# Softmax probabilities scaled on VectorE before they are transposed, in place of inverse sums spread over output rows on TensorE

## The edit

VectorE multiplies both heads' probabilities of a unit in place by their inverse sums, one tensor-scalar operation of 128x512 for each head. The transposes wait for these. The two products that spread the inverse sums over rows, the copy of their result and the semaphore `pn_e` go, and the evacuation of a unit's output is a plain copy.

```diff
             def turned(u):
-                pe.wait_ge(s["ex"], on("ex") + u + 1)
+                pe.wait_ge(s["pn"], on("pn") + u + 1)
...
             def values(u):
-                pe.wait_ge(s["pn"], on("pn") + u + 1)
                 if u >= 2:
                     pe.wait_ge(s["o_b"], on("o_b") + u - 1)
...
                 bank = A_BANK[u % 2]
-                for i in range(2):
-                    mm(bank[HD * i:HD * i + HD, P:2 * P], p_inv[u % 2][:, i:i + 1].broadcast_to([P, HD]), ident,
-                       start=True, stop=True)
                 pe.wait_ge(s["pt_e"], on("pt_e") + u + 1)
...
             def unit_out(u):
                 pair, b = divmod(u, NB)
                 dve.wait_ge(s["pv"], on("pv") + u + 1)
-                bank = A_BANK[u % 2]
-                V.tensor_copy(n_sb[u % 2], bank[:, P:2 * P]).then_inc(s["pn_e"], 1)
-                dve.wait_ge(s["pn_e"], on("pn_e") + u + 1)
-                TT(aq[pair][:, P * b:P * b + P], bank[:, 0:P], n_sb[u % 2], ALU.mult).then_inc(s["o_b"], 1)
+                V.tensor_copy(aq[pair][:, P * b:P * b + P], A_BANK[u % 2][:, 0:P]).then_inc(s["o_b"], 1)
...
                 dve.wait_ge(s["ex"], on("ex") + u + 1)
-                if u >= 2:
-                    dve.wait_ge(s["pv"], on("pv") + u - 1)
-                V.reciprocal(p_inv[u % 2], p_sum[u % 2]).then_inc(s["pn"], 1)
+                link(V.reciprocal(p_inv[u % 2], p_sum[u % 2]))
+                for i in range(2):
+                    p = p_sb[u % 2][:, i, :]
+                    ins = TS(p, p, p_inv[u % 2][:, i:i + 1], None, ALU.mult)
+                ins.then_inc(s["pn"], 1)
```

More of the change, by code:

```diff
@@ L282, in trunk @@
             qk="PE: attention scores", mx="DVE: row maxima",
-            ex="ACT: probabilities", pn="DVE: inverse sums of a unit", pt="PE: probabilities transposed",
-            pt_e="ACT: transposed probabilities evacuated", pv="PE: attention output of a unit, inverse sums by row",
-            pn_e="DVE: inverse sums by row evacuated", o_b="DVE: o_b of a unit", u5="u stored, loaded by chunk, then S5 chunk matrix loaded",
+            ex="ACT: probabilities", pn="DVE: probabilities of a unit times their inverse sums", pt="PE: probabilities transposed",
+            pt_e="ACT: transposed probabilities evacuated", pv="PE: attention output of a unit",
+            o_b="DVE: o_b of a unit", u5="u stored, loaded by chunk, then S5 chunk matrix loaded",
             ang="Pool: S5 angles, denominators",
@@ L313, in trunk @@
             kv_e=4, r_ln=5, r_rs=5, ho_s=2, ex=16, ho_r=3, pt_e=16, bt_e=4, ke=8, y5_e=1, gx=4, h2_a=4,
-            rlT_e=4, rms2=1, gx2=1, sx=1, ev_d=13, dve=161, lb=3, h_k=4, q_silu=4, h_c=4, head=4, r_y=5, hs_m=4,
-            r_done=5, state=4, mx=16, pn=16, o_a=2, pn_e=16, o_b=16, res=16, bt_v=4, xr=8, z=4,
+            rlT_e=4, rms2=1, gx2=1, sx=1, ev_d=13, dve=177, lb=3, h_k=4, q_silu=4, h_c=4, head=4, r_y=5, hs_m=4,
+            r_done=5, state=4, mx=16, pn=16, o_a=2, o_b=16, res=16, bt_v=4, xr=8, z=4,
             kdiag=1, xs=1, y5_v=1, ge=2, z5=2, o_c=2, h2_d=4, kept=4, sel=2, gs=1, dest=2, moe=10, h=4, pool=154,
@@ L450, in trunk @@
         S_BANK, T_BANK, A_BANK = (0, 2), 4, (pb[6], pb[7])
-        n_sb = [ring[:, 1, 3584 + P * i:3712 + P * i] for i in range(2)]
         def sync_program(sp, layer):
```

## What the kernel has to compute

```python
def attend(q_blk):
    s = jnp.einsum('bkgqd,bksd->bkgqs', q_blk, kh) * scale   # 8 query heads, 2 kv heads, 512 keys
    p = jax.nn.softmax(s, axis=-1)
    return jnp.einsum('bkgqs,bksd->bkgqd', p, vh)
o = lax.map(attend, qb)                                      # blocks of 128 queries
```

## The kernel as it stood

| what | value |
|---|---|
| median of 3 runs | 1585.46 us (1584.69 to 1585.79) |
| the profiled execution's own time | 1585.26 us |
| its span in the profile | 1583.4 us |
| PE busy | 1530.6 us, 97% |
| DVE busy | 621.3 us, 39% |
| ACT busy | 425.2 us, 27% |
| POOL busy | 377.4 us, 24% |
| DMA, mean over the span | 297 GB/s |

### Its profile

The page is one execution under the profiler, slowest core; times in us unless marked ns, Lnnn a source line. Parts: engine busy times, 40 slices in busy tenths (PEclk is TensorE's granted clock), DMA queues, the critical chain, the costliest instruction groups (busy, mean ns, idle before and its releaser), DMA issues.

```text
span 1583.4 us, 20219 instructions
## 1 busy us (share of the span) xinstructions
PE 1530.6 (97%) x8156; PEld 785.9 (50%) x8156; DVE 621.3 (39%) x1244; ACT 425.2 (27%) x762; POOL 377.4 (24%) x432
## 2 busy tenths in 40 slices
PE   8999999999999999998999999999999999999986
PEld 4655566555444444443347546655554444444432
DVE  2697546462122212311427965474522122123114
ACT  3654641211111111111235547403111111111102
POOL 4671790000000000000265637600000000000003
PEclk9999999999999999999999999999999999999999
DMA  9300403959999999999950003059699999999997
GB/s 394 145 0 14 147 1 89 426 220 424 427 426 428 426 428 426 428 425 429 363 247 1 1 29 132 1 175 409 240 426 427 425 427 426 428 427 428 427 426 305
DMA packets 58546, 470.02 MB, mean 297 GB/s; under 512 B 19481, under 2 KB 19609, under 8 KB 30258
## 3 DMA queue, kind: packets, MB, share of 16 engines
q1 hardware_dynamic: 51202, 452.37, 68.9%
q0 software_dynamic: 7104, 16.24, 2.7%
q10 hardware_dynamic: 144, 0.07, 0.0%
HBM read 447.69 MB, written 26.74 MB: 300 GB/s over the span
## 4 chain that ended last, share of the span: by engine, by line
PE 82%; DMA 9%; DVE 6%; ACT 2%; issue 1%; POOL 0%; SPq 0%; POOLq 0%; DVEq 0%; ACTq 0%
PE bank L1029 24%; PE bank L1068 12%; PE bank L670 10%; PE bank L1019 9%; PE bank L801 7%; DMA ring<-wu 5%; DMA ring<-wd 2%; PE bank L745 2%; PE bank L732 2%; PE bank L662 2%; PE bank L762 2%; PE bank L1006 1%; PE bank L1053 1%; PE bank L656 1%; PE bank L878 1%
## 5 line engine op out<-in xcount | busy, mean ns | idle before, releaser
L2266 POOL DMA_INDIRECT expert_rows<-raw_qd,store_rows x60 | 58.8, 980 | 1002.5 <-ACT raw_qd L1470 944.3
L1029 PE MATMUL bank<-ring,hbuf 128*64 128x512 f32 x640 | 281.2, 593 | 6.8 <-DMA ring<-wu 6.8
L1030 PE MATMUL bank<-ring,hbuf 128*64 128x512 f32 x640 | 281.4, 593 | 0.0
L2018 DVE COPY raw_qd<-bank 128x256 f32<-128x256 f32 x64 | 27.2, 424 | 642.0 <-PE bank L1053 642.0
L670 PE MATMUL bank<-hbuf,ring 128*128 128x512 f32 x480 | 210.1, 595 | 0.6 <-DVE hbuf L1533 0.6
L1029 PEld LDWEIGHTS bank<-ring,hbuf 128*64 128x64 f32 x640 | 86.8, 137 | 185.4 <-issue 185.1
L1029 PE MATMUL bank<-raw_qd,hbuf 128*64 128x512 f32 x372 | 163.7, 592 | 3.6 <-DMA hbuf<-wu 3.6
L1068 PE MATMUL bank<-ring,raw_qd 128*64 128x512 f32 x352 | 160.4, 598 | 5.7 <-DVE raw_qd L2018 3.1
L1070 PE MATMUL bank<-ring,raw_qd 128*64 128x512 f32 x352 | 160.5, 598 | 0.0
L1019 PE MATMUL bank<-raw_qd,x 128*128 128x192 f32 x896 | 159.5, 332 | 0.0
L1463 ACT ACTIVATE raw_qd<-bank 64x512 f32<-64x512 f32 x64 | 37.8, 590 | 416.7 <-PE bank L1030 416.7
(11 more groups left out here) (401 smaller groups left out, 2247.2 us busy)
## 6 DMA issues: line engine op xcount, KB each, us to landing
ring<-wg SPq DMA_DIRECT2D x38, 2048.0 KB, 19.2
ring<-wd SPq DMA_DIRECT2D x38, 2048.0 KB, 19.8
ring<-wu SPq DMA_DIRECT2D x34, 2048.0 KB, 22.2
ninth_slot<-wd SPq DMA_DIRECT2D x20, 2048.0 KB, 20.2
raw_qd<-wg SPq DMA_DIRECT2D x18, 2048.0 KB, 19.7
hbuf<-wu SPq DMA_DIRECT2D x18, 2048.0 KB, 23.3
ring<-w_in SPq DMA_DIRECT2D x6, 2048.0 KB, 19.4
raw_qd<-wg SPq DMA_DIRECT2D x6, 1792.0 KB, 12.5
```

Source lines behind the costliest of these rows:

```text
L1029: mm(pb[2 + par][0:CAP, :], tokens[:, k, :], gates[k], start=(k == 0), stop=(k == KT - 1))
L1030: last = mm(pb[2 + par][CAP:P, :], tokens[:, k, :], ups[k], start=(k == 0), stop=(k == KT - 1))
L2266: G.indirect_dma_start(out=half_rows, out_offset=bass.IndirectOffsetOnAxis(ap=store_i[:, e:e + 1], axis=0), in_=y_sb[e % 2], in_offset=Non ...
```

## Timing with the edit

The kernel now needs 4.0% more time.

The changed kernel takes 1650.33 us (median of 4, 1649.65 to 1651.42), the kernel before 1585.62 us in the same comparison. The ratio is 1.0402, with a 95% interval of 1.0388 to 1.0417. The profiled execution has a span of 1648.6 us against 1583.4.

A forecast was written before the change was run, and what follows sets the result against it. TensorE was taken to pace the attention at 3.33 us a unit, GpSimd's tables to bound S5's start. S5 inputs 3.4 us later in each layer, 6 to 7 us in all, gave 1591.5 us, 1580 to 1602 at 8 in 10.

The forecast's parts named there:

- The sign: Whole kernel: slower by over 0.2% at 0.67, within 0.2% at 0.13, faster by over 0.2% at 0.2.
- GpSimd would be the one that is hurt, by 9 us a layer, and S5 would wait for its tables: S5 tables beside attention: 30 VectorE operations x 0.49 x 0.6 is 9 us; tables end near 241 us, inputs start 3.4 later.
- the sum: The prediction's reckoning per layer: GpSimd loses 9 us, then 2.3 us from tables' end to S5 inputs, starting about 243.3 us.
- The multiplications would take 0.49 us each and VectorE would stay below TensorE's pace: Attention unit: VectorE gets two 0.49 us operations, loses about 0.3 us, stays below the 3.33 us period except beside first HGRN norms.
- Taking the products away would leave TensorE some 3 us earlier at the end of each attention, after 0.1 to 0.2 us a unit given back: Attention: 0.37 us of products off each unit, 5.9 us a layer; waiting for ScalarE's evacuation returns 0.1 to 0.2 a unit.
- The S5 stage would cap any gain, since its tables end 2.85 us before they are used: S5 entry: last table ends 232.24 us, VectorE evacuates at 235.09, so even unhurt GpSimd caps the gain near 3 to 5 us.

## Looking back

### Why the prediction was wrong

The sign was right, but by another way than the one forecast, and the size was not right: 6 us of loss were forecast and 64.7 came, and the measured 1650.3 us lies far above the range of 1580 to 1602. The main cause: VectorE's new in-place multiplications read and write SBUF, and beside GpSimd's long two-source instructions such a multiplication ended only when the one that ran had ended. While GpSimd built the S5 tables in instructions of 3.9 to 4.4 us, the multiplications took about 2.5 to 4.5 us instead of 0.49, twelve of 32 in each layer, and an attention unit took 7.95 us (8.9 beside the longer instructions) instead of 3.33, six of 16 in each layer. Multiplying by 1.0 in the same place, on the otherwise untouched kernel before, gave 1655.4 us, so these instructions alone make a loss of that size.

The Trainium skill, in "SBUF — State Buffer", section "SBUF: two separate sides", says that VectorE in a two-port mode and GpSimd share a port pair under "an exclusive lock, not a bandwidth split", held for the whole instruction. The traces agree: cutting GpSimd's instructions from 2048 or 2304 elements to 256 or 288 left it as busy (53.0 of 54 us, against 52.9) and brought the longest multiplication from 4.53 to 0.96 us. One row differs: a multiplication of 0.49 us ran wholly inside a GpSimd tensor-scalar of 1.53 us. The Trainium skill's "VectorE: DVE Perf Modes", section "Why PSUM operands drop a tier", says that a PSUM operand rules the two-port mode out. With the source in PSUM, all 64 multiplications took 740 to 752 ns, those beside GpSimd instructions of full length too, and none waited.

- *GpSimd would be the one that is hurt, by 9 us a layer, and S5 would wait for its tables.* This is the step that failed: the wait fell on VectorE, to which the sum gave none. In the trace of the kernel before I had seen one GpSimd product lose 0.21 us where a tensor-scalar of VectorE overlapped its start, scaled that loss by the overlap, and gave it all to GpSimd. In that row the VectorE instruction had started 0.13 us ahead of GpSimd's. While it builds the tables GpSimd pauses for 0.1 us at most between instructions, so VectorE nearly always comes second and waits. The first layer's tables ended only 1.06 us later, and VectorE lost 102.2 - 64 x 0.486 = 71 us over its 64 multiplications, nearly all of it in 24 of them. A loss by share of overlap was the wrong form: the wait is as long as the rest of the other engine's instruction. It put S5's wait in the wrong place too: the first layer's attention ended some 33 us after its tables, and S5 waited for the attention.
- *The multiplications would take 0.49 us each and VectorE would stay below TensorE's pace.* That is true only without the neighbour: with the tables held back they took 0.486 us in the median. Beside the tables VectorE set the pace of a unit.
- *Taking the products away would leave TensorE some 3 us earlier at the end of each attention, after 0.1 to 0.2 us a unit given back.* The size was wrong. Without long GpSimd instructions a unit took 3.32 us against 3.33 before, so practically all 0.37 us were given back. The values product waits for ScalarE's evacuation of the transposes (1.03 us and a step of 0.14), and its own 16 matmuls stand for 1.10 us in the chain where they stood for 0.87. With the tables held back in both kernels, an attention took 72.4 and 72.3 us in the changed one and 72.8 twice in the old one: 0.4 to 0.5 us a layer gained, not 3. The times, 1658.1 and 1660.4 us, don't differ beyond the spread.
- *The S5 stage would cap any gain, since its tables end 2.85 us before they are used.* The trace of the change could not show it, as the attention ended long after the tables. The wait itself is real: in the changed kernel with GpSimd's work cut into pieces the attention had its old length, the tables ended 17.0 us later (249.28 against 232.24), S5 waited for them, and the time was 1612.8 us. There the S5 inputs started 3.6 us after the tables' end; the sum had taken 2.3. That was with TensorE at half of its full clock, after an idle time of 10.7 us.

### What to carry to other kernels

Before an fp32 instruction with its source and its destination in SBUF, or with two sources there, is put on VectorE, look at what GpSimd runs in that stretch: the price here was not a share of overlap but the rest of GpSimd's instruction, up to its full length, once for each such VectorE instruction. The row from which the forecast was made, in which VectorE had started first, showed only what GpSimd pays, so note which engine started first. And work that fills a wait for another engine, as the spread of the inverse sums did, cost next to nothing; taking it away brought next to nothing either.

### What the runs showed that was not expected

- The two engines fell into step: one multiplication for each GpSimd instruction, 7.95 us a unit beside two GpSimd instructions of 7.92 us together, while GpSimd's 128x2048 multiplications went from 3.87 to 3.92 us in the median.
- Not every GpSimd instruction holds a multiplication up: one of 0.49 us (182.00 to 182.48) ran wholly inside a GpSimd tensor-scalar of 128x288, which lasted from 181.23 to 182.76 us. What the runs show is shown for GpSimd's two-source instructions and for one copy, beside which a multiplication took 2.1 us.
- Two-source instructions of VectorE are held in the same way: the HGRN norms took 3.60 and 4.22 us when they fell beside the long tables, against 0.74 and 1.07 us before.
- Where TensorE had sat idle for the tables, what its clock cost afterwards differed from profile to profile. With the tables held back the S5 inputs of the first layer took 14.2 us in the changed kernel (mean granted clock 0.97) and 21.2 us in the one before (0.65). In the second layer it was the other way round (0.76 and 0.99), so such times are best compared by stage.
- An fp32 multiplication of 128x512 by a scalar takes 0.486 us from SBUF and 0.748 us from PSUM. Beside GpSimd's long instructions the slower form is by far the quicker.
- Cutting a GpSimd product of 128x2048 into eight costs: 8 x 0.65 = 5.2 us against 3.87.
